# Low-rank stage of an RWKV branch merged into the stage behind it

## The chip, the cores and the metric

The kernel runs on one core of a Trainium2 chip. The metric is the device time of one execution in microseconds: 4272.42 us, the median of three runs (4266.43 to 4279.12). The engines are called as the profile calls them: PE multiplies matrices and transposes, PEld is its loading of weights, DVE, ACT and POOL work on vectors, SP issues the transfers between HBM and the on-chip memory. All arithmetic of the stretch around the change is in float32.

## The reference, cut to what matters

Two layers run over 128 context and 512 latent tokens with the same weights. Each has a mixer of three branches (mLSTM, differential attention, RWKV-7) and a routed expert layer. What the change touches is the input of the RWKV branch:

```python
def centred_shift_mix(z, mu):
    zp = jnp.pad(z, ((0, 0), (1, 1), (0, 0)))
    zs = 0.5 * (zp[:, :-2] + zp[:, 2:])
    return z + mu * (zs - z)

def rwkv_branch(u_rw, lp, S0):            # u_rw is mixed by centred_shift_mix before
    r, k, v, wd, ad, gd = split_sizes(u_rw, (RW_W, RW_W, RW_W, 2 * RW_LORA_W, 2 * RW_LORA_A, RW_LORA_G))
    w_raw = lp['rw_w0'] + jnp.einsum('bldr,drc->bldc', jnp.tanh(wd.reshape(bsz, n, 2, RW_LORA_W)), lp['rw_w_up'])
    w = jnp.exp(-DECAY_SCALE * jax.nn.sigmoid(w_raw))
    a = jax.nn.sigmoid(lp['rw_a0'] + jnp.einsum('bldr,drc->bldc', ad.reshape(bsz, n, 2, RW_LORA_A), lp['rw_a_up']))
    g = jax.nn.sigmoid(gd) @ lp['rw_g_up']
    kk = k * lp['rw_kk_s']; kk = kk * lax.rsqrt(jnp.sum(kk * kk, -1, keepdims=True) + 1e-12)
    kt = k[:, :, None] * (1.0 + (a - 1.0) * lp['rw_ka'])
    kka = kk[:, :, None] * a
    ...                                    # two scans (forward, backward) with r, w, kk, kka, kt, v; norm; y * g
```

So receptance r, keys k and values v are each a projection of the 1024 channels to 512, done by the kernel for one pair of heads (128 columns) at a time. Decay, rate and gate go through a low-rank step: one projection to three groups of 128 columns for all heads, a mix with the neighbouring tokens, a tanh or sigmoid, and an up-projection for each head pair.

## The kernel before

A layer is a row of stages. In a stage each engine has a program of its own, written out in order; engines meet by semaphores, and a barrier of all engines ends the stage. The stages around the change are `attention_heads`, `rwkv_lora`, `rwkv_heads` and `merge`, called by `layer` in this order. hT holds the normalised tokens, transposed: 8 blocks of 128 channels by 640 tokens. A projection of 128 columns is done in two halves of 320 tokens, each 8 products in one bank of PSUM (`ps`). The profile counts two PE instructions for each float32 product.

**Attention** (L938 and on) runs over 4 heads of 5 token tiles. SP's program for head h (L945) asks for the caches of h, waits until h is projected, asks for the weights of h + 1 into the same buffer `w_da`, and stores v and k. At head 3 it asks instead for the low-rank weights `w_lora` into `g.w_rw` (L956). At the end PE does the transposes of the last probabilities (L1074), the products with the values (L1088), and `turn_back` (L1041), which transposes the normed output after DVE and POOL have normed it; DVE's scaling into yT (L1208) ends the stage.

**rwkv_lora** (L1444) projects the three low-rank groups (L1470, 96 PE instructions, banks 0 to 5), copies them with ACT into `lora_z` (L1484), mixes them on DVE (`shift_mix`, L1418 to L1420) and applies tanh to the first and sigmoid to the third. When the six halves are done, SP asks for the weights of head 0 into the same buffer `g.w_rw` (L1457); when they are there, PE projects receptance and keys of head 0 (`project_rkv`, L1431).

**rwkv_heads** (L1506) first prepares head 0: up-projections (`ups`, L1649) for the rates (UPA) and decays (UPW), the sums of squared keys (`norm_sums`, L1658), values (`project`, L1639), then the first pair products (`pair_a`, L1727 to L1729, and `pair_b`, L1737) for chunk 0. Small results go through two shared banks of PSUM, 0 and 7, in the order that `uses` lists; the next use of a bank waits until the last one has been taken. Then a loop runs over 20 chunks, 5 for each head pair: per chunk an inverse is built by squares (L1761), fourth powers (L1768), third powers (L1776, L1777, which need DVE's sum with the unit matrix, L2328) and three levels of updates; ACT copies between the steps (L2047, L2051, L2059), works out the exponents for the next chunk (L2035 to L2037), and in the gaps the projections for the next head are done (`beside`).

ACT's functions live in tables: where one is needed that is not loaded, the program has an ACT_TABLE_LOAD ahead of it.

Of the kernel before, what the change touches and what calls it, by code (L numbers as in the profile page):

```python
# [885 lines left out]
def attention_heads(nc, g, l):  # L886

    NK = NT + 1
    with ExitStack() as mem:
# [48 lines left out]
        with stage(nc, "cache_k_loaded0", "cache_k_loaded1", "cache_v_loaded0", "cache_v_loaded1", "proj_ready", "v_ready", "ss_ready", "mean_ready", "inv_ready", "qk_ready",  # L938
# [7 lines left out]
            def _(sp):  # L946
                for h in range(H):
# [12 lines left out]
                    sp.dma_start(g.outs["k"][l, h], qk[:, h % 2, 0, 2:4].rearrange("p m d -> p (m d)")).then_inc(st.k_stored, 16)  # L960
                sp.wait_ge(st.v_stored, 16 * H)
# [34 lines left out]
            def _(pe):  # L996
# [56 lines left out]
                for T in range(H * NT):  # L1053
# [35 lines left out]
                    i.then_inc(st.o_ready, 1)  # L1089
                turn_back(H - 1)  # L1090

# [331 lines left out]
def project_rkv(nc, g, pe, n, q, banks, ready, taken, arrived=None):  # L1423

    if q == 0:
        if n == 0:
            pe.wait_ge(g.w_rw_loaded, arrived)
        if 2 <= n < 4:
            pe.wait_ge(taken, n)
    for k in range(4 * q, 4 * q + 4):  # L1430
        m = nc.tensor.matmul(g.ps[:, banks[n % 2], 0:HALF], g.w_rw[:, k, n // 2, :], g.hT[:, k, half(n % 2)], start=k == 0, stop=k == KB - 1)  # L1431
    if q == 1:
        m.then_inc(ready, 1)


def take_rkv(nc, g, act, lane, n, banks, ready, taken):

    act.wait_ge(ready, n % 4 + 1)
    for part, of, to in PIECES:
        if part == n % 2:  # L1440
            lane(nc.scalar.copy(g.z[:, n // 2, to], g.ps[:, banks[part], of]), taken)


def rwkv_lora(nc, g, l):  # L1444


    with ExitStack() as mem:
        def sb(name, shape):
            return mem.enter_context(nc.sbuf_tensor(name, shape, F32))
        w = g.w_rw  # L1450
        z = sb("lora_z", [P, 3, PAD])
        tmp = sb("lora_tmp", [P, PAD])
        with stage(nc, "zero_ready", "rkv_zeroed", "proj_ready", "z_ready", "mixed", "rkv_ready", "rkv_taken", "mu_ready", "act_chain", "dve_chain") as st, nc.Block() as block:
            @block.sync
            def _(sp):
                sp.wait_ge(st.proj_ready, 6)
                sp.dma_start(w[:], g.ins["w_rw"][l, 0]).then_inc(g.w_rw_loaded, 16)  # L1457

            @block.gpsimd
            def _(pool):  # L1460
                nc.gpsimd.memset(g.z[:], 0.0).then_inc(st.rkv_zeroed, 1)
                nc.gpsimd.memset(g.src[:], 0.0).then_inc(st.rkv_zeroed, 1)

            @block.tensor
            def _(pe):
                arrived = pe.snap(l * (16 * (H + 1)) + 16)
                pe.wait_ge(g.w_rw_loaded, arrived)
                for n in range(6):
                    for k in range(KB):
                        m = nc.tensor.matmul(g.ps[:, n, 0:HALF], w[:, k, n // 2, :], g.hT[:, k, half(n % 2)], start=k == 0, stop=k == KB - 1)  # L1470
                    m.then_inc(st.proj_ready, 1)
                arrived = pe.snap(l * (16 * (H + 1)) + 32)
                for n in range(4):
                    for q in range(2):
                        project_rkv(nc, g, pe, n, q, (6, 7), st.rkv_ready, st.rkv_taken, arrived)

            @block.scalar
            def _(act):
                lane = Lane(act, st.act_chain)
                act.wait_ge(st.zero_ready, 1)  # L1480
                for s in range(3):
                    for part, src, dst in PIECES:
                        act.wait_ge(st.proj_ready, 2 * s + part + 1)
                        lane(nc.scalar.copy(z[:, s, dst], g.ps[:, 2 * s + part, src]), st.z_ready)  # L1484
                for s, f in ((0, ACT.Tanh), (2, ACT.Sigmoid)):
                    act.wait_ge(st.mixed, s + 1)
                    lane(nc.scalar.activation(g.loraT[:, s, INNER], g.loraT[:, s, INNER], f))
                act.wait_ge(st.rkv_zeroed, 2)
                for n in range(4):
                    take_rkv(nc, g, act, lane, n, (6, 7), st.rkv_ready, st.rkv_taken)  # L1490

            @block.vector
            def _(dve):
                lane = Lane(dve, st.dve_chain)
                v = nc.vector
                lane(v.memset(z[:], 0.0))
                lane(v.memset(g.loraT[:], 0.0), st.zero_ready)
                mu = g.col[:, COL["mu_lora"][0]:COL["mu_lora"][1]]
                lane(v.tensor_scalar(g.mu[:, 0], mu, 0.5, None, ALU.mult))
                lane(v.tensor_scalar(g.mu[:, 1], mu, -1.0, 1.0, ALU.mult, ALU.add))  # L1500
                for s in range(3):
                    dve.wait_ge(st.z_ready, 3 * (s + 1))
                    shift_mix(nc, lane, z, s, g.loraT[:, s], g.mu[:, 0, s:s + 1], g.mu[:, 1, s:s + 1], tmp, st.mixed)


def rwkv_heads(nc, g, l):  # L1506
# [20 lines left out]
    with ExitStack() as mem:  # L1527
# [43 lines left out]
        vt = room[:, 28 * P:38 * P].rearrange("p (b t c) -> p b t c", b=2, t=NT)  # L1571
        turn = lambda part, d: hh[part ^ d]
        flat = lambda t: t.rearrange("p j s d t -> p (j s d t)")

        with stage(nc, "up_loaded0", "up_loaded1", "state_loaded0", "state_loaded1", "zeroed", "side_ready0", "side_ready1", "side_taken0", "side_taken1",
# [40 lines left out]
            def _(pool):  # L1616
                nc.gpsimd.memset(states, 0.0).then_inc(st.zeroed, 1)
# [3 lines left out]
            def _(pe):  # L1621
# [8 lines left out]
                def project(h, i, q):  # L1630
                    which, p = {K: (1, 0), K + 1: (1, 1), R: (0, 0), R + 1: (0, 1), V: (2, 0), V + 1: (2, 1)}[i]
                    bank = g.ps[:, 7 * (i % 2), 0:HALF]
                    if q == 0:
                        side(h, i)
                        if i == K:
                            arrived = pe.snap(l * (16 * (H + 1)) + 16 * (h + 3))
                            pe.wait_ge(g.w_rw_loaded, arrived)
# [5 lines left out]
                def ups(h, i):  # L1643
                    for i in (i, i + 1):
                        kind, p = int(i < UPG), (i - (UPA if i < UPG else UPW)) // 2
                        rows = hh[i % 2]
                        if i == UPA:
# [3 lines left out]
                def up_gate(h):  # L1651
                    for i in (UPG, UPG + 1):
# [228 lines left out]
                ups(-1, UPA)  # L1881
                ups(-1, UPA + 2)
# [61 lines left out]
            def _(act):  # L1944
# [31 lines left out]

                def roots(h):
# [879 lines left out]
```

## Time and profile before

| | |
|---|---|
| median of 3 runs | 4272.42 us (4266.43 to 4279.12) |
| profiled execution | 4278.05 us, span 4276.1 us |
| mean granted clock of PE | 0.926 of 2.4 GHz |
| busy over the span | PE 86%, PEld 56%, DVE 38%, ACT 22%, POOL 5% |
| low-rank stage, layer 1 | from 593.9 us; RWKV stage from 649.3; first chunk of its loop from 679.7 |

The profile is one execution. A row of the timeline names its start, its length, the engine, the source line, output and inputs, how many instructions were merged into the row, and in brackets how long the engine was idle before and whose instruction ended that. The granted clock is a share of 2.4 GHz; 0.50 is 1.2 GHz.

### The profile page before, as it was taken

How to read it: one execution, taken by the hardware profiler on the slowest of the kernel's cores; microseconds unless marked ns; L12 is line 12 of the kernel's file. 1: busy time of each engine (PE TensorE's matmuls, PEld its weight loads, DVE VectorE, ACT ScalarE, POOL GpSimd, SP SyncE). 2: the span in 40 equal slices, each digit the busy share in tenths (PEclk: the TensorE clock that was granted, in tenths of full speed). 3: DMA queues.
4: the chain of work that ended last, by engine and by line, in shares of the span. 5: the costliest groups of instructions: out<-in, count | busy, mean ns of one | idle time of the engine just before them, and what ended most of it. 6: DMA issues, size and time to landing. Idle time of an engine off the chain costs nothing. (4 is left out here: it accounts for less than half of the span.)

```text
span 4276.1 us, 83734 instructions
## 1 busy us (share of the span) xinstructions
PE 3680.5 (86%) x35496; PEld 2385.0 (56%) x35496; DVE 1632.4 (38%) x3984; ACT 923.0 (22%) x2150; POOL 221.0 (5%) x224
## 2 busy tenths in 40 slices
PE   4887878998799959999958878789886999599998
PEld 2674546666688724444336745466665886244443
DVE  1445535656532241111124545366665222411111
ACT  2222222333321110000022212233333210100000
POOL 0001100000000001111100011000000000011110
PEclk8998978999999979999979989789998999799999
DMA  5400100000032149999853010000001321599997
GB/s 229 178 6 19 35 31 22 20 19 4 3 131 69 52 178 364 391 395 397 327 233 140 5 36 34 19 18 20 19 4 35 108 67 45 218 378 397 393 393 298
DMA packets 86977, 612.54 MB, mean 143 GB/s; under 512 B 14133, under 2 KB 26421, under 8 KB 52293
## 3 DMA queue, kind: packets, MB, share of 16 engines
q1 hardware_dynamic: 74308, 584.02, 34.9%
q0 software_dynamic: 12288, 23.07, 2.5%
q8 instruction: 284, 4.65, 0.4%
q14 instruction: 97, 0.79, 0.1%
HBM read 581.33 MB, written 30.97 MB: 143 GB/s over the span
## 5 line engine op out<-in xcount | busy, mean ns | idle before, releaser
L2583 PE MATMUL ps<-expert_w,expert_xT 128*64 128x512 f32 x2048 | 458.0, 600 | 3.3 <-DVE expert_xT L2672 3.3
L2583 PEld LDWEIGHTS ps<-expert_w,expert_xT 128*64 128x64 f32 x2048 | 142.1, 138 | 288.7 <-issue 283.1
L1314 PE MATMUL ps<-merge_h_high,merge_w_high 128*128 128x320 f32 x768 | 261.7, 341 | 19.5 <-DVE merge_h_low L1378 19.5
L1007 PE MATMUL ps<-w_da,hT 128*128 128x384 f32 x640 | 228.8, 510 | 16.5 <-PEq L129 13.1
L1315 PE MATMUL ps<-merge_h_low,merge_w_high 128*128 128x320 f32 x768 | 239.6, 312 | 0.0
L1316 PE MATMUL ps<-merge_h_high,merge_w_low 128*128 128x320 f32 x768 | 239.2, 311 | 0.0
L2588 PE MATMUL ps<-expert_w,expert_xT 128*32 128x256 f32 x4096 | 234.3, 380 | 0.0
L2583 PE MATMUL ps<-expert_w,expert_hT_l 128*64 128x512 f32 x1024 | 226.8, 595 | 1.0 <-ACT expert_hT_l L2657 1.0
L1321 PE MATMUL ps<-yT,merge_w 128*128 128x320 f32 x768 | 222.1, 432 | 0.0
L1639 PE MATMUL ps<-hT,w_rw 128*128 128x320 f32 x640 | 216.5, 466 | 0.3
L2588 PEld LDWEIGHTS ps<-expert_w,expert_xT 128*32 128x32 f32 x4096 | 126.5, 110 | 128.8 <-issue 51.9
L1007 PEld LDWEIGHTS ps<-w_da,hT 128*128 128x128 f32 x640 | 123.5, 200 | 100.0 <-issue 24.0
L1321 PEld LDWEIGHTS ps<-yT,merge_w 128*128 128x128 f32 x768 | 141.3, 189 | 45.9
L2654 ACT ACTIVATE expert_sig_l<-ps 128x512 f32<-128x512 f32 x32 | 19.1, 597 | 670.2 <-PE ps L2583 670.2
L1314 PEld LDWEIGHTS ps<-merge_h_high,merge_w_high 128*128 128x128 f32 x768 | 146.4, 191 | 27.7 <-DVE merge_w_low L1371 20.2
L2677 DVE TENSOR_TENSOR expert_sig_l<-expert_sig_l,ps 128x512 f32<-128x512 f32 x32 | 22.0, 688 | 356.1 <-ACT expert_sig_l L2654 356.1
L2059 ACT COPY rw_XX<-ps 128x256 f32<-128x256 f32 x240 | 89.4, 373 | 307.8 <-PE ps L1786 303.5
L1315 PEld LDWEIGHTS ps<-merge_h_low,merge_w_high 128*128 128x128 f32 x768 | 146.3, 191 | 7.4
L1316 PEld LDWEIGHTS ps<-merge_h_high,merge_w_low 128*128 128x128 f32 x768 | 146.1, 190 | 0.0
L2583 PEld LDWEIGHTS ps<-expert_w,expert_hT_l 128*64 128x64 f32 x1024 | 70.6, 137 | 135.1 <-issue 128.0
L1333 PE MATMUL ps<-merge_w,mergedT 128*128 128x512 f32 x320 | 137.7, 592 | 0.0
L1639 PEld LDWEIGHTS ps<-hT,w_rw 128*128 128x128 f32 x640 | 113.4, 195 | 40.7 <-issue 3.9
(424 smaller groups left out, 6420.4 us busy)
## 6 DMA issues: line engine op xcount, KB each, us to landing
expert_w<-in_w_expert SPq DMA_DIRECT2D x192, 2048.0 KB, 18.7
w_mod_ring<-in_w_mod SPq DMA_DIRECT2D x32, 1024.0 KB, 7.0
merge_w<-in_w_merge SPq DMA_DIRECT2D x48, 512.0 KB, 3.7
w_mod_first<-in_w_mod SPq DMA_DIRECT2D x8, 2048.0 KB, 13.6
w_ml<-in_w_ml SPq DMA_DIRECT2D x6, 2048.0 KB, 7.5
w_da<-in_w_da SPq DMA_DIRECT2D x8, 1536.0 KB, 6.7
w_rw<-in_w_rw SPq DMA_DIRECT2D x8, 1536.0 KB, 6.3
merge_w<-in_w_merge SPq DMA_DIRECT2D x48, 256.0 KB, 4.0
```

The lines of the kernel that those rows point to most:

```text
L1007: m = nc.tensor.matmul(g.ps[:, bank_of(h, t), 0:3 * P], g.hT[:, k, tile(t)], w[:, k, :], start=k == 0, stop=k == KB - 1)
L1314: nc.tensor.matmul(bank, high[:, k], xh, start=q == 0 and k == 0, stop=False)
L1315: nc.tensor.matmul(bank, high[:, k], xl, start=False, stop=False)
L1316: m = nc.tensor.matmul(bank, rest[:, k], xh, start=False, stop=q == 1 and k == 3)
L1321: m = nc.tensor.matmul(g.ps[:, 2 * (n % 4) + 1, 0:HALF], w[:, u, 4 * b + k, :], g.yT[:, H * b + k, half(p)], start=k == 0, stop=k == H - 1)
L1333: m = nc.tensor.matmul(g.ps[:, n % 4, :], mT[:, k, tile(t)], out_weights(c, k), start=k == 0, stop=k == KB - 1)
L1639: m = mm(bank, w[:, k, which, :], g.hT[:, k, half(p)], start=k == 0, stop=k == KB - 1)
L2059: lane(s.copy(all_x[:, :, part], got_x[:, :, part]), st.x_taken)
L2583: m = mm(g.ps[64 * n:64 * n + 64, bank, :], lhs, w[:, j, kk, 512 * n:512 * n + 512], start=first, stop=last)
L2588: m = mm(g.ps[32 * n:32 * n + 32, bank, 0:256], lhs, w[:, j, kk, 256 * n:256 * n + 256], start=first, stop=last)
L2654: lane(nc.scalar.activation(sig_l[:], g.ps[:, H1L, :], ACT.Sigmoid), st.sig_ready)
L2677: lane(v.tensor_tensor(sig_l[:], sig_l[:], g.ps[:, H1L, :], ALU.mult))
```

## The change

The stage `rwkv_lora` goes, and its work is put into the two stages around it. The low-rank weights get the room of the mLSTM weights (`g.w_ml`, no longer used by then), so the weights of head 0 and the low-rank weights are both requested in attention at head 0, behind its stores. The key products of head 0 are done in attention's tail: two before the last value products, nine before `turn_back`, five behind it. The RWKV stage starts with four of the six low-rank halves, then norm sums, decay up-projections, receptance, rate up-projections, the other two low-rank halves, and the values, whose second half comes between `pair_a` and `pair_b`. The third low-rank mix is done by DVE ahead of the mix of the values, and its sigmoid by ACT in chunk 1 of the loop. POOL clears only the edges of the padded tiles.

```diff
@@ attention_heads, SP, for each head h
-                    else:
-                        sp.dma_start(g.w_rw[:], g.ins["w_lora"][l]).then_inc(g.w_rw_loaded, 16)
...
+                    if h == 0:
+                        sp.dma_start(g.w_rw[:], g.ins["w_rw"][l, 0]).then_inc(g.w_rw_loaded, 16)
+                        sp.dma_start(lora_weights(g), g.ins["w_lora"][l]).then_inc(g.w_lora_loaded, 16)
@@ attention_heads, PE
+                    if T + 1 == H * NT:
+                        pe.wait_ge(g.w_rw_loaded, pe.snap(l * (16 * H) + 16))
+                        pe.wait_ge(st.prob_ready, 2 * T + 2)
+                        early_keys(nc, g, 0, range(2))
...
                         i = nc.tensor.matmul(g.ps[:, 6, 0:P], probT[:, b], val[:, h % 2, 0 if t == 0 else b + 1], start=b == 0, stop=b == nb - 1)
                     i.then_inc(st.o_ready, 1)
+                early_keys(nc, g, 0, range(2, KB))
+                early_keys(nc, g, 1, range(3))
                 turn_back(H - 1)
+                early_keys(nc, g, 1, range(3, KB))
@@ in place of project_rkv, take_rkv and rwkv_lora
+def lora_weights(g):
+    return g.w_ml[:].rearrange("p k a b -> p (k a b)")[:, 0:KB * 3 * P].rearrange("p (k a b) -> p k a b", k=KB, a=3)
+def early_keys(nc, g, p, ks):
+    for k in ks:
+        nc.tensor.matmul(g.ps[:, 7 * p, 0:HALF], g.w_rw[:, k, 1, :], g.hT[:, k, half(p)], start=k == 0, stop=k == KB - 1)
@@ rwkv_heads
-            return [12, 13, 14, 15, 10, 11, 18, 19, 20, 21, 22, 23]
+            return [10, 11, 18, 19, 20, 21, 6, 7, 12, 13, 14, 15, 22, 23]
@@ rwkv_heads, POOL
+                ends = lambda t: t[:, :, 0:PAD:PAD - 1]
+                for t in (z, g.loraT, src):
+                    nc.gpsimd.memset(ends(t), 0.0).then_inc(st.pads, 1)
+                nc.gpsimd.memset(z[:, :, P + 1:P + 3], 0.0).then_inc(st.pads, 1)
+                for t in lora_z:
+                    nc.gpsimd.memset(t[:, 0:PAD:PAD - 1], 0.0).then_inc(st.pads, 1)
+                    nc.gpsimd.memset(t[:, P + 1:P + 3], 0.0).then_inc(st.pads, 1)
@@ rwkv_heads, PE
+                def lora(n):
+                    if n == 0:
+                        pe.wait_ge(g.w_lora_loaded, pe.snap(l * 16 + 16))
+                    for k in range(KB):
+                        m = mm(g.ps[:, 1 + n, 0:HALF], lora_weights(g)[:, k, n // 2, :], g.hT[:, k, half(n % 2)], start=k == 0, stop=k == KB - 1)
+                    m.then_inc(st.lora_ready, 1)
...
-                ups(-1, UPA)
-                ups(-1, UPA + 2)
+                for n in range(4):
+                    lora(n)
+                pe.wait_ge(st.early_taken, 2)
                 norm_sums(-1)
                 ups(-1, UPW)
                 ups(-1, UPW + 2)
-                for p in range(2):
-                    for q in range(4):
-                        project(-1, V + p, q)
+                for q in range(4):
+                    project(-1, R, q)
+                for q in range(4):
+                    project(-1, R + 1, q)
+                ups(-1, UPA)
+                ups(-1, UPA + 2)
+                lora(4)
+                lora(5)
+                for q in range(4):
+                    project(-1, V, q)
+                pe.wait_ge(st.z_ready, 9)
                 for d in range(2):
                     pair_a(0, d)
+                for q in range(4):
+                    project(-1, V + 1, q)
                 for d in range(2):
                     pair_b(0, d)
@@ rwkv_heads, ACT, chunk 1 of head 0
+                        if gap == 0 and not h:
+                            act.wait_ge(st.mixed, 3)
+                            lane(s.activation(g.loraT[:, 2, INNER], g.loraT[:, 2, INNER], ACT.Sigmoid), st.lora_done)
@@ rwkv_heads, ACT, ahead of the loop
-                sigmoids(-1, UPA)
-                sigmoids(-1, UPA + 2)
+                ...                        # copies of the early keys into z
+                take_lora(0)
+                act.wait_ge(st.mixed, 1)
+                lane(s.activation(g.loraT[:, 0, INNER], g.loraT[:, 0, INNER], ACT.Tanh), st.lora_done)
+                take_lora(1)
                 roots(-1)
                 sigmoids(-1, UPW)
                 sigmoids(-1, UPW + 2)
+                take_z(-1, R)
+                take_z(-1, R + 1)
+                sigmoids(-1, UPA)
+                sigmoids(-1, UPA + 2)
                 exponents(0)
+                take_lora(2)
@@ rwkv_heads, DVE, ahead of the loop
                 parameters(0)
+                dve.wait_ge(st.pads, 10)
+                dve.wait_ge(st.early_taken, 2)
                 mix(0, 1)
                 square_k(0)
+                mix_lora(0)
+                mix_lora(1)
+                for part in range(4):
+                    inverse_norm(0, part)
+                keys(0, 0)
+                decays(0)
+                sums(0)
+                z_there(0, R)
+                z_there(0, R + 1)
                 mix(0, 0)
                 rates(0)
...
                 mask_b(0)
+                mix_lora(2)
                 mix_v(0)
```

## Rows read from the trace of the kernel before

**Rows 1.** Groups by line: busy us, mean ns, idle before and its end.

```profile
L1431 PE MATMUL ps<-hT,w_rw 128*128 128x320 f32 x128 | 38.6, 466 | 12.8 <-DMA w_rw<-in_w_rw 12.8
...
L1649 PE MATMUL ps<-loraT,rw_up 64*128 64x322 f32 x128 | 42.9, 558 | 26.9 <-ACT rw_sq L1980 9.5 <-DMA rw_up<-in_w_up 8.5 <-ACT rw_lw L1966 7.0
```

**Rows 2.** Windows: us, busy PE, PEld, DVE, ACT, POOL; granted clock; DMA, GB/s.

```profile
598.00:602.00 4.00, 4.00 (x16) 2.81 (x16) 0.34 (x2) 0.59 (x2) 0.00 (x0) 1.00 0.00 0
...
658.00:662.00 4.00, 2.31 (x5) 0.99 (x4) 3.08 (x4) 2.92 (x4) 0.00 (x0) 0.50 0.00 0
```

**Rows 3.** Timeline, first chunk: start us, length us, engine, line.

```profile
676.56 0.30 PE L1729 MATMUL ps<-rw_ar,rw_bk 64*64 64x64 f32 x8
...
678.56 0.67 PE L1737 MATMUL ps<-rw_ar,rw_bk 64*64 64x128 f32 x16 [1.70 <-DVE x L2308]
...
683.38 0.48 PE L1776 MATMUL ps<-rw_near_eye,rw_first 64*64 64x64 f32 x4
```

**Rows 4.** Timeline, low-rank stage: the block and one mix.

```profile
593.88 28.07 PE L1470 MATMUL ps<-hT,w_rw 128*128 128x320 f32 x96 [2.48 <-PEq L129]
...
597.77 23.66 PEld L1470 LDWEIGHTS ps<-hT,w_rw 128*128 128x128 f32 x88 [0.20 <-issue]
...
605.34 0.83 DVE L1418 TENSOR_TENSOR lora_tmp<-lora_z 128x642 f32<-128x642 f32 x1 [6.95 <-ACT lora_z L1484]
...
606.79 0.89 DVE L1420 SCALAR_TENSOR_TENSOR loraT<-lora_z,rw_mu,lora_tmp 128x642 f32<-128x642 f32 x1
```

**Rows 5.** Timeline, attention's tail.

```profile
580.66 1.24 PE L1074 MATMUL ps<-const,da_prob 128*128 128x128 f32 x5 [1.89 <-DVE da_prob L1193]
...
582.73 2.50 PE L1088 MATMUL ps<-da_v,da_probT 128*128 128x128 f32 x10 [0.82 <-ACT da_probT L1134]
...
590.07 1.33 PE L1045 MATMUL ps<-const,da_o 128*128 128x128 f32 x5 [4.84 <-DVE da_o L1203]
591.51 1.14 DVE L1208 TENSOR_SCALAR yT<-ps,da_lam 128x512 f32<-128x512 f32 x2 [1.50 <-PE ps L1045]
```

**Rows 6.** Timeline, head of the RWKV stage, PE.

```profile
651.84 0.85 PE L1649 MATMUL ps<-loraT,rw_up 64*128 64x322 f32 x4 [4.24 <-DMA rw_up<-in_w_up]
...
653.37 2.00 PE L1649 MATMUL ps<-loraT,rw_up 64*128 64x322 f32 x4 [0.67 <-ACT rw_a L1966]
...
655.80 2.51 PE L1658 MATMUL ps<-rw_sq,const 128*128 128x322 f32 x4 [0.43 <-DVE rw_sq L2153]
...
664.75 11.24 PE L1639 MATMUL ps<-hT,w_rw 128*128 128x320 f32 x32
```

**Rows 7.** Timeline, head of the RWKV stage, DVE from rates to factors.

```profile
658.15 0.83 DVE L2164 TENSOR_SCALAR rw_a<-rw_a 128x1288 f32<-128x1288 f32 x1
...
659.84 4.76 DVE L2159 RECIPROCAL rw_sq<-rw_sq 128x161 f32<-128x161 f32 x4 [0.85 <-ACT rw_sq L1980]
...
673.97 0.42 DVE L2289 TENSOR_TENSOR rw_bk<-rw_kb,rw_ex 128x256 f32<-128x256 f32 x1
```

**Rows 8.** Timeline, low-rank stage, ACT: the table load and the sigmoid.

```profile
624.98 1.28 ACT L1487 ACT_TABLE_LOAD   x1 [1.75 <-DVE loraT L1420]
626.28 0.74 ACT L1487 ACTIVATE loraT<-loraT 128x642 f32<-128x642 f32 x1
```

**Rows 9.** Timeline, chunk 1 of the loop, ACT.

```profile
708.20 0.59 ACT L2051 COPY rw_XX<-ps 128x512 f32<-128x512 f32 x1 [2.22 <-PE ps L1777]
...
710.84 0.78 ACT L2059 COPY rw_XX<-ps 128x256 f32<-128x256 f32 x2 [0.48 <-PE ps L1786]
```

**Rows 10.** Transfers (KB each, us to landing); then the timeline.

```profile
da_kT<-in_cache_k SPq DMA_DIRECT2D x8, 64.0 KB, 2.5
...
out_v<-da_v SPq DMA_DIRECT2D x8, 64.0 KB, 6.3
...
380.43 0.36 SPq L950 DMA_DIRECT2D da_kT<-in_cache_k  x1
...
438.21 0.80 PE L1035 MATMUL ps<-da_kT,da_qT 64*128 64x128 f32 x4
```

More of the change, by code:

```diff
@@ L1420, in shift_mix @@
     lane(v.scalar_tensor_tensor(out=out[:, INNER], in0=z[:, s, INNER], scalar=mu_rest, in1=tmp[:, INNER], op0=ALU.mult, op1=ALU.add), signal)
[L1423 to L1433, printed above, removed]
@@ L1436, in take_rkv @@
[L1436 to L1503, printed above, removed]
@@ L1571, in rwkv_heads @@
         vt = room[:, 28 * P:38 * P].rearrange("p (b t c) -> p b t c", b=2, t=NT)
+        lora_z = [room[:, 0:PAD], room[:, 6 * P:6 * P + PAD], y[:].rearrange("p b t c -> p (b t c)")[:, 0:PAD]]
         turn = lambda part, d: hh[part ^ d]
         flat = lambda t: t.rearrange("p j s d t -> p (j s d t)")
-        with stage(nc, "up_loaded0", "up_loaded1", "state_loaded0", "state_loaded1", "zeroed", "side_ready0", "side_ready1", "side_taken0", "side_taken1",
+        with stage(nc, "lora_ready", "z_ready", "mixed", "lora_done", "early_taken", "pads", "up_loaded0", "up_loaded1", "state_loaded0", "state_loaded1", "zeroed", "side_ready0", "side_ready1", "side_taken0", "side_taken1",
                    "prm_ready", "sq_ready", "root_taken", "keys_ready", "v_mixed",
@@ L1646, in ups @@
                         rows = hh[i % 2]
-                        if i == UPA:
+                        if h < 0 and i in (UPA, UPW):
+                            pe.wait_ge(st.mixed if i == UPA else st.lora_done, 2 if i == UPA else 1)
+                        if i == (UPW if h < 0 else UPA):
                             pe.wait_ge(up_loaded[(h + 1) % 2], 16 * ((h + 1) // 2 + 1))
                         mm(side(h, i)[:, 0:PHALF], up[rows, (h + 1) % 2, kind, :], g.loraT[rows, kind, phalf(p)], start=True, stop=True).then_inc(side_ready[i % 2], 1)
+                def lora(n):
[4 more added lines that the diff above has]
+                    m.then_inc(st.lora_ready, 1)
                 def up_gate(h):
+                    if h == 0:
+                        pe.wait_ge(st.lora_done, 2)
                     for i in (UPG, UPG + 1):
@@ L1975, in take_z, with take_lora @@
                     taken(h, i, s.copy(z[:, which, to], got[:, of_]))
+                def take_lora(which):
+                    for part, of_, to in PIECES:
+                        act.wait_ge(st.lora_ready, 2 * which + part + 1)
+                        lane(s.copy(lora_z[which][:, to], g.ps[:, 1 + 2 * which + part, of_]), st.z_ready)
                 def roots(h):
@@ L2075, in take_sk @@
                     lane(s.copy(sk[:, part].rearrange("p j c -> p (j c)"), g.ps[:, 5, P:2 * P]), st.sk_taken)
-                sigmoids(-1, UPA)
-                sigmoids(-1, UPA + 2)
+                for part in range(2):
+                    pieces = [(of_, to) for p, of_, to in PIECES if p == part]
+                    for i, (of_, to) in enumerate(pieces):
+                        lane(s.copy(z[:, 1, to], g.ps[:, 7 * part, of_]), st.early_taken if i + 1 == len(pieces) else None)
+                take_lora(0)
+                act.wait_ge(st.mixed, 1)
+                lane(s.activation(g.loraT[:, 0, INNER], g.loraT[:, 0, INNER], ACT.Tanh), st.lora_done)
+                take_lora(1)
                 roots(-1)
@@ L2143, in mix, with mix_lora @@
                     shift_mix(nc, lane, z, s, src[:, 1 + s], prm[:, h % 2, 12 + s:13 + s], prm[:, h % 2, 15 + s:16 + s], tmp, signal)
+                def mix_lora(which):
+                    zl, out = lora_z[which], g.loraT[:, which]
+                    dve.wait_ge(st.z_ready, 3 * (which + 1))
+                    lane(v.tensor_tensor(tmp[:, INNER], zl[:, 0:PAD - 2], zl[:, 2:PAD], ALU.add))
+                    lane(v.tensor_scalar(tmp[:, INNER], tmp[:, INNER], g.mu[:, 0, which:which + 1], None, ALU.mult))
+                    lane(v.scalar_tensor_tensor(out=out[:, INNER], in0=zl[:, INNER], scalar=g.mu[:, 1, which:which + 1], in1=tmp[:, INNER], op0=ALU.mult, op1=ALU.add), st.mixed)
                 def mix_k(h):
@@ L2379, in take_output @@
                             lane(v.tensor_copy(yt, got), st.out_taken)
+                mu = g.col[:, COL["mu_lora"][0]:COL["mu_lora"][1]]
+                lane(v.tensor_scalar(g.mu[:, 0], mu, 0.5, None, ALU.mult))
+                lane(v.tensor_scalar(g.mu[:, 1], mu, -1.0, 1.0, ALU.mult, ALU.add))
                 parameters(0)
+                dve.wait_ge(st.pads, 10)
+                dve.wait_ge(st.early_taken, 2)
                 mix(0, 1)
                 square_k(0)
+                mix_lora(0)
[7 more added lines that the diff above has]
+                z_there(0, R + 1)
                 mix(0, 0)
                 rates(0)
-                for part in range(4):
-                    inverse_norm(0, part)
-                for part in range(3):
-                    keys(0, part)
-                decays(0)
-                sums(0)
-                for part in range(3, 6):
+                for part in range(1, 6):
                     keys(0, part)
@@ L2730, in hybrid_step @@
         g.w_da_loaded = mem.enter_context(nc.semaphore("w_da_loaded"))
+        g.w_lora_loaded = mem.enter_context(nc.semaphore("w_lora_loaded"))
         g.w_rw_loaded = mem.enter_context(nc.semaphore("w_rw_loaded"))
```

5 lines of the change are left out of this document (2 added, 3 removed).

## The prediction

> **What bounds the kernel now.** I read PE: first the list of groups by line with the idle time before each and what ended it; then busy time and granted clock by windows of 4 us; then the timeline of all engines from the end of attention to the first chunk of the RWKV loop. PE is the busiest engine over the whole span, but that average says nothing of this stretch. The list of groups shows two waits that no arithmetic needs, summed over the two layers: 12.8 us for the weights of head 0, requested only when the low-rank projections have finished with the buffer that both share, and 8.5 us for the up-projection weights, requested at the head of the next stage [rows 1]. The windows show a second loss: in dense blocks PE is granted its full 2.4 GHz (1.00), in the thin stretch of four-instruction groups it is at 1.2 GHz (0.50) [rows 2]. So what can be won is PE idle and half-clock time. The matrix work stays as it was, and the one figure to work out is when PE can start the third powers of chunk 0, from where the RWKV loop goes on as before.
>
> In layer 1 that point is 683.38 [rows 3]; the low-rank block starts at 593.88 [rows 4]. It takes 89.5 us. The sums in rows 1 are twice what layer 1 shows, so I work out one layer and double it.
>
> **The attention tail.** The diff puts the 16 key products of head 0 (32 PE instructions, two to each float32 product) into the tail, where PE has little to do. Prices: 88 weight loads of the dense block run in 23.66 us, 0.27 us an instruction at full clock; the first eight of that block take the other 4.4 us, 0.54 each at half clock [rows 4].
> Four instructions go between the transposes that end at 581.9 and the value products that began at 582.73 [rows 5]. PE is at half clock there, so they take 2.1 us, to 584.0, and hold the value products up by 1.3 us. Those took 2.50 us at half clock; the longer busy stretch should bring PE to full clock during them, and I take 1.7 (bounds 1.25 and 2.50). They end at 585.7, 0.5 us later than before.
> Eighteen instructions go into the gap of 4.84 us before the transposes of 590.07 [rows 5]. At full clock they take 18 x 0.27 = 4.84 us, the gap itself, so the norm of the outputs on DVE and POOL hides them; at half clock they take 9.7 and the transposes wait 4.9.
> The last ten come behind these transposes, beside DVE's two scalings that end at 592.65 [rows 5]. Transposes to 591.3 (half of 1.33 at full clock), then 2.7: PE ends at 594.0. The stage now ends with PE, 1.35 us later than it did with DVE. That is my cost; the bounds are 0 and 10.2 (all at half clock: 586.5 + 9.7 + 1.3 + 5.4 = 602.9).
>
> **The new head of the RWKV stage.** The end of one stage, its barrier, two memsets of DVE and the two waits go. The up weights, waited for 4.2 us before, are now needed 17 us after their request. From the start of the stage, along PE:
> (1) Low-rank projections 0 to 3, 64 instructions: 17.2 us. The tail ahead is busy, so I take full clock; a cold start adds 2.1. Beside it ACT copies the early keys, DVE does the parameters, the key mix, its squares and the first low-rank mix (2.34 us, from 605.34 to 607.68 [rows 4]). That is ready after about 12 us; the 5 us left cover the ten small memsets of POOL and whatever they hold up on DVE.
> (2) Norm sums, roots and the decay up-projections wait for ACT in turn. Before, from the start of the sums (655.80) to the release of the next projection (664.75) was 8.95 us, with both table loads in it [rows 6]. The order within is the same: 8.95, of which at most 3 could go if PE were at full clock.
> (3) Receptance, 32 instructions. The 32 of the same shape at 664.75 took 11.24 us, coming from the same thin stretch [rows 6]: 11.24, or 8.6 all at full clock.
> (4) The rate up-projections: 1.52 us between two rounds, then 0.85 for four instructions [rows 6], and 0.1 for the copy of receptance ahead of them: 2.5.
> (5) Low-rank projections 4 and 5 and the first half of the values, 48 instructions: 12.9. With (4) they cover DVE. Its work from rates to factors took 16.2 us before, of which 4.8 are reciprocals that now come earlier [rows 7]; with receptance's mix of 2.34 it needs at most 13.8 of the 15 us. Without this cover PE would wait here.
> (6) First pair products 0.9 (675.99, where the values end, to 676.86 [rows 3, 6]), second half of the values 16 x 0.27 = 4.3. DVE's masks lie beside them.
> (7) From the second pair products to the third powers was 683.38 - 678.56 = 4.82 us [rows 3], set by DVE: mask, value mix, eye sum. The diff puts the third low-rank mix between them, 2.34 us that nothing hides: 7.16.
> Sum: 17.2 + 8.95 + 11.24 + 2.5 + 12.9 + 0.9 + 4.3 + 7.16 = 65.15 us, against 89.5. The layer wins 89.5 - 65.15 - 1.35 = 23.0 us at this point.
>
> **The sigmoid in the loop.** It leaves the old stage, where PE was waiting for weights beside it, for ACT's queue in chunk 1 of head 0, ahead of the copy of the third powers. Queued behind it are that copy, the exponents and the next inverse's copies, on which PE waits. A load of 1.28 us and 0.74 us of sigmoid [rows 8] go into the 2.22 us that ACT idled before that copy [rows 9]. The exponents that follow need their own table back: another 1.28 us, behind which stands a copy that had waited 0.48 us for PE [rows 9]. It comes 0.8 us late, and I charge 0.8 (bounds 0 and 2.56).
> "ScalarE: Activation LUTs", section What ACT_TABLE_LOAD costs, of the Trainium skill puts a switch at about 2.66 us, 1.28 of load and 1.38 of drain. The trace agrees on the 1.28; the idle before this load is booked to DVE [rows 8], and no row separates a drain. By the page, as an estimate, the two switches in chunk 1 would cost 2.8 us more in each layer, and the forecast would come out 5.6 us higher.
>
> **The moved transfers.** Both loads of 1.5 MB are now issued by SP at head 0, behind the load of the next attention weights. A 64 KB store that stands behind such a load lands after 6.3 us, a 64 KB load on a free queue after 2.5 [rows 10]: what is issued later lands later. So the two put some 12.6 us ahead of the caches of head 1, issued from 380.43 on, with first scores at 438.21 [rows 10]: hidden. Only if they shared the transfer engines with the load ahead of them would PE wait for that one, at most 6.3 us a layer. I take 0.
>
> **Sum.** 23.0 - 0.8 = 22.2 us a layer, 44.4 in two. The profiled execution took 4278.05 us (span 4276.1), so it would take 4233.7. It lies 5.6 us above the median of the three runs, 4272.42; from that median the forecast is 4228 us.
>
> **The rivals.**
> A. A table switch costs more than its load. The idle of 1.75 us before the load in rows 8 would hold part of it. In chunk 1 the first switch has 0.2 us of slack and the second none: at most 3.3 us a layer, 4235 us. For it: the load seen follows idle time. Against: that idle has a releaser of its own. The page above speaks for it.
> B. The tail stays at half clock. The stage ends 10.2 instead of 1.35 us late, 8.85 more a layer: 4246 us. For it: the four-instruction groups there run at half clock up to the end [rows 5]. Against: PE idled between them, and the change fills that.
> C. The transfers collide with the attention weights ahead: 6.3 a layer, 4241 us. Against: rows 10.
> D. Half clock through the tail and all of (1): B and 64 x 0.27 = 17.3 more, 26.15 a layer against 22.2: 4280 us, no change. Against: the dense block in rows 2 is at 1.00.
> E. Slower: PE stays at half clock over the whole merged stretch. Of its 212 instructions my sum has 24 at half clock; 180 more at 0.27 are 48.6 us, 26.4 more than the 22.2 won: 4325 us. It decides from 82 such instructions on (22.2 / 0.27). For it: a stretch at 0.50 in rows 2. Against: the 32 instructions at 664.75 need 11.24 us and not 17.3, so PE came to full clock within that block [rows 6].
> F. The waits only move: DVE, not PE, is last in (5) and (6). It would have to be 24 us later, for which I find no work; I put it with D.
>
> **How the numbers follow.** The forecast 0.60, A 0.13, B 0.11, C 0.06, D and F 0.06, E 0.04. 0.3%, 12.8 us, is about what a measurement of this kernel can tell from no change. Forecast, A, B and C are faster by more: 0.90; D and F make 0.06, E 0.04. Low end: the half-clock prices of (2) and (3) and the tail's 1.35 gone, 7 us a layer, and runs that scatter by 6: 4208. High end: B with A, or with a cold start in (1), and scatter: 4256.
>
> **What would show it.** Right: no PE wait for weights between attention and the loop; key products in the gap before the last transposes; the low-rank block at 1.00 from its start; the stage starting some 1.3 us later and third powers some 66.5 us after the old start; table loads in chunk 1 ahead of the sigmoid and of the exponents. Wrong: a granted clock of 0.50 in the block, PE waiting for DVE's factors, a wait in the projections of head 1 in attention, or a chunk 1 grown by over 3 us.

## The result, and the profile after

| | us, median (lowest to highest) | runs |
|---|---|---|
| before, on the same chip | 4275.77 (4266.43 to 4280.71) | 4 |
| after | 4228.54 (4223.32 to 4230.36) | 4 |

The ratio is 0.989, 95% interval 0.9872 to 0.9907: 47.2 us faster, where 44.4 were forecast. The profiled execution of after took 4227.3 us (span 4225.4, against 4276.1).

TensorE is the profile's PE, VectorE its DVE, ScalarE its ACT. To see where the time went, I divide both spans at three points of each layer: the last probability transposes of attention, the start of chunk 2 and the start of chunk 19 of the loop (the row of `rw_near` 64x64, x32). What lies between the last two is called chunks 2 to 19 below. TensorE's work is edited only between the last transposes and chunk 2; the two loads are asked for ahead of that, in attention at head 0.

| stretch, us | before | after | difference |
|---|---|---|---|
| start of the run to the last transposes of layer 1 | 580.66 | 578.79 | -1.87 |
| to chunk 2, layer 1 (edited) | 145.93 | 121.74 | -24.19 |
| chunk 2 to chunk 19, layer 1 | 418.05 | 415.72 | -2.33 |
| to the last transposes of layer 2 | 1559.07 | 1561.70 | +2.63 |
| to chunk 2, layer 2 (edited) | 146.00 | 121.77 | -24.23 |
| chunk 2 to chunk 19, layer 2 | 418.03 | 416.09 | -1.94 |
| to the end | 1008.41 | 1009.58 | +1.17 |

The edited stretches give 48.4 us. The others move by up to 2.6 us either way, the loop from chunk 2 to 19 without any edit in it; what that is, experiments 5 to 9 ask.

TensorE's timeline in the tail of attention, layer 1 (start, length, what it waited for in brackets), answers to [rows 5]:

```profile
578.79 1.23 PE L1075 MATMUL ps<-const,da_prob 128*128 128x128 f32 x5 [1.89 <-DVE da_prob L1201]
579.82 2.34 PE L1439 MATMUL ps<-hT,w_rw 128*128 128x320 f32 x4
581.95 1.48 PE L1093 MATMUL ps<-da_v,da_probT 128*128 128x128 f32 x10
583.26 5.01 PE L1439 MATMUL ps<-hT,w_rw 128*128 128x320 f32 x18
588.26 0.77 PE L1046 MATMUL ps<-const,da_o 128*128 128x128 f32 x5
588.87 2.86 PE L1439 MATMUL ps<-hT,w_rw 128*128 128x320 f32 x10
```

The three groups at line 1439 are the early keys. The gap of 4.84 us before the last transposes is gone: 18 key instructions fill it (5.01 us), and these transposes take 0.77 us instead of 1.33. The head of the merged stage answers to [rows 3], [rows 4] and [rows 6]:

```profile
592.73 17.49 PE L1601 MATMUL ps<-hT,w_ml 128*128 128x320 f32 x64 [1.00 <-PEq L129]
610.06 1.25 PE L1613 MATMUL ps<-rw_sq,const 128*128 128x322 f32 x4
612.82 1.27 PE L1595 MATMUL ps<-loraT,rw_up 64*128 64x322 f32 x4 [1.51 <-ACT rw_sq L1951]
615.57 1.69 PE L1595 MATMUL ps<-loraT,rw_up 64*128 64x322 f32 x4 [1.48 <-ACT rw_lw L1932]
617.20 10.20 PE L1583 MATMUL ps<-hT,w_rw 128*128 128x320 f32 x32
627.33 2.96 PE L1595 MATMUL ps<-loraT,rw_up 64*128 64x322 f32 x8
630.21 8.88 PE L1601 MATMUL ps<-hT,w_ml 128*128 128x320 f32 x32
...
643.33 0.34 PE L1682 MATMUL ps<-rw_ar,rw_bk 64*64 64x64 f32 x8
...
648.69 0.67 PE L1692 MATMUL ps<-rw_ar,rw_bk 64*64 64x128 f32 x16
...
655.55 0.48 PE L1731 MATMUL ps<-rw_near_eye,rw_first 64*64 64x64 f32 x4 [3.06 <-DVE rw_near_eye L2320]
```

The low-rank block begins at 0.27 us an instruction. TensorE's waits from the tail to chunk 1 (us in total, times, longest) hold no transfer any more, against [rows 1]; those not shown are of 1.0 us and less:

```profile
PE ps L1731 <- DVE rw_near_eye L2320: 3.1, 1, 3.1
PE ps L1075 <- DVE da_prob L1201: 1.9, 1, 1.9
PE ps L1595 <- ACT rw_sq L1951: 1.5, 1, 1.5
PE ps L1595 <- ACT rw_lw L1932: 1.5, 1, 1.5
```

Windows (busy PE, PEld, DVE, ACT, POOL, then granted clock) of the tail, the block, the receptance and chunk 0, against [rows 2]:

```profile
584.00:588.00 4.00, 4.00 (x16) 2.66 (x14) 2.25 (x3) 0.00 (x0) 1.36 (x2) 1.00 0.00 0
596.00:600.00 4.00, 4.00 (x16) 2.83 (x15) 3.64 (x5) 0.59 (x2) 0.00 (x0) 1.00 0.25 66
616.00:620.00 4.00, 4.00 (x10) 2.17 (x9) 3.86 (x5) 1.14 (x3) 0.00 (x0) 0.57 0.00 0
656.00:660.00 4.00, 3.18 (x60) 3.02 (x58) 1.75 (x7) 1.61 (x4) 0.00 (x0) 0.50 0.02 4
```

So the tail behind its first four key instructions (2.34 us, where 2.1 were charged at the lower clock) and the block run at 2.4 GHz; behind the two waits of 1.5 us, and in chunk 0 behind the wait of 3.06, the granted clock falls to the lower level for a while.

### The profile page after: what moved, and what is told of

It reads as the page before. It is cut to its first block and busy times, and to the rows that moved or that the text cites. A ratio compares the mean times of both kernels' runs of the same rounds, so it can differ in the third digit from the quotient of the medians.

```text
span 4225.4 us, 83708 instructions
## 1 busy us (share of the span) xinstructions
PE 3662.4 (87%) x35496; PEld 2374.0 (56%) x35496; DVE 1626.6 (38%) x3980; ACT 924.7 (22%) x2152; POOL 213.8 (5%) x240
## 5 line engine op out<-in xcount | busy, mean ns | idle before, releaser
L1583 PE MATMUL ps<-hT,w_rw 128*128 128x320 f32 x704 | 231.8, 459 | 0.0
L1008 PEld LDWEIGHTS ps<-w_da,hT 128*128 128x128 f32 x640 | 123.4, 200 | 99.9 <-issue 23.8
L1322 PEld LDWEIGHTS ps<-merge_h_high,merge_w_high 128*128 128x128 f32 x768 | 146.0, 190 | 27.8 <-DVE merge_w_low L1379 20.4
L1583 PEld LDWEIGHTS ps<-hT,w_rw 128*128 128x128 f32 x704 | 124.2, 193 | 44.1 <-issue 2.4
```

What stands on the lines that cost most here:

```text
L1008: m = nc.tensor.matmul(g.ps[:, bank_of(h, t), 0:3 * P], g.hT[:, k, tile(t)], w[:, k, :], start=k == 0, stop=k == KB - 1)
L1322: nc.tensor.matmul(bank, high[:, k], xh, start=q == 0 and k == 0, stop=False)
L1583: m = mm(bank, w[:, k, which, :], g.hT[:, k, half(p)], start=k == 0, stop=k == KB - 1)
```

## The experiments

Each was timed beside the kernel before (4274 to 4277 us, medians). Beside its time I give the edited stretch, last transposes to chunk 2 in layers 1 and 2; after has 121.7 and 121.8.

**1. Own rooms and early loads alone, on the kernel before.**

```diff
-                        sp.dma_start(g.w_rw[:], g.ins["w_lora"][l]).then_inc(g.w_rw_loaded, 16)
+                    if h == 0:
+                        sp.dma_start(g.w_rw[:], g.ins["w_rw"][l, 0]).then_inc(g.w_rw_loaded, 16)
+                        sp.dma_start(lora_weights(g), g.ins["w_lora"][l]).then_inc(g.w_lora_loaded, 16)
```

> The kernel before with one part of the change alone: low-rank weights in a room of their own, both loads asked for at head 0 of attention; stages, order and clears as before. Theory (the waits and the clock add up as in the sum): the 6.3 us wait goes and the receptance and key block follows the low-rank block without a gap, so it starts at full clock and also loses its 2.1 us of half clock: 8.4 us a layer, about 17 of 4276: 4259 us. Rival (the wait was only the last of several that end together, ACT's sigmoid and copies would take its place): 0 to 2 us a layer, 4272 to 4276 us.

Measured: 4250.81 us (4249.15 to 4253.36), ratio 0.9948 (0.9931 to 0.9964); stretch 135.9 and 135.1, so 10.1 and 10.9 won. TensorE's projections of receptance and keys in the kernel before, then its rows in this run:

```profile
628.27 19.32 PE L1431 MATMUL ps<-hT,w_rw 128*128 128x320 f32 x64 [6.33 <-DMA w_rw<-in_w_rw]
```

```profile
618.04 17.39 PE L1432 MATMUL ps<-hT,w_rw 128*128 128x320 f32 x64
639.54 1.44 PE L1649 MATMUL ps<-loraT,rw_up 64*128 64x322 f32 x4 [4.11 <-DMA rw_up<-in_w_up]
...
652.82 10.23 PE L1639 MATMUL ps<-hT,w_rw 128*128 128x320 f32 x32
```

The wait of 6.3 us for `w_rw` is gone, and with it more than itself: the 64 projections take 17.39 us instead of 19.32, because TensorE no longer comes to them from a wait. The up weights are still waited for. The 32 value instructions take 10.23 us instead of 11.24 [rows 6] although they come from the same thin groups as before: the granted clock rises 2.8 us into them, in the kernel before 4.8 us. Chunk 0 is 0.9 us shorter. In the profiled execution layer 2's unedited chunks 2 to 19 took 4.5 us less than before (413.5 against 418.0), so the time of this run, 23.4 us under before, is not the edit's alone.

**2. The key products back in the head of the stage** (after, without the three calls of `early_keys` in the tail, all 32 instructions at the start of the stage).

> The changed kernel with the early keys taken out of attention's tail and put at the head of the RWKV stage, ahead of the low-rank projections. Theory (PE's time fills the head, and the keys were hidden in the tail): 32 instructions at 0.27 us come back, 8.6 us, and since the tail leaves PE at half clock the first eight take 2.1 more; the tail ends 0.7 earlier: 10 us a layer slower than the changed kernel, 4248 us, start of the stage to third powers 73 us instead of 62.8. Rival (the head is bound by ACT and DVE, not PE): under 3 us a layer, 4229 to 4234 us.

Measured: 4247.21 (4244.59 to 4251.89), ratio 0.9939 (0.9922 to 0.9955); stretch 132.0 and 132.0, 10.2 us a layer more than after.

```profile
587.83 1.33 PE L1046 MATMUL ps<-const,da_o 128*128 128x128 f32 x5 [4.84 <-DVE da_o L1204]
591.63 10.88 PE L1432 MATMUL ps<-hT,w_rw 128*128 128x320 f32 x32 [2.48 <-PEq L129]
```

```profile
580.00:584.00 4.00, 2.50 (x10) 2.21 (x10) 0.44 (x1) 0.80 (x2) 0.00 (x0) 0.50 0.00 0
```

The gap of 4.84 us is back, the tail is at the lower clock, and the keys cost 10.88 us where they stand. In the tail they had cost 0.72. It works as forecast, and is with experiment 1's 10.1 and 10.9 us one of the two large parts of the gain. What is left of the 24.2 us, some 4, was not tried alone: the wait of 4.24 us for the up weights and the end of a stage are gone, and the sigmoid in the loop is paid.

**3. Low-rank projections 4 and 5 moved up behind 0 to 3** (`for n in range(6): lora(n)`, the two later calls gone): the same work without the cover for VectorE.

> The changed kernel with low-rank projections 4 and 5 moved up, directly behind 0 to 3, so that they no longer lie beside DVE's work from rates to factors. Theory (step 5: they cover DVE): the factors are ready 10.5 us after the receptance block ends, PE then has only 7.3 us of work until it needs them and waits 3.3 us for DVE in front of the first pair products; about 6 to 7 us over both layers: 4235 us. Rival (PE's total is all that counts, order is free): no wait, 4228 us.

Measured: 4234.99 (4233.82 to 4238.37), ratio 0.9911 (0.9894 to 0.9927); stretch 126.4 and 126.4, 4.6 us more than after.

```profile
624.42 10.77 PE L1583 MATMUL ps<-hT,w_rw 128*128 128x320 f32 x32
...
645.74 0.49 PE L1682 MATMUL ps<-rw_ar,rw_bk 64*64 64x64 f32 x8 [3.03 <-DVE rw_bk L2279]
```

TensorE waits 3.03 us for VectorE's last factor, where 3.3 was expected. The rest is longer work: behind that wait the pair products (0.5 us a group instead of 0.3) and the second half of the values (5.31 instead of 4.57), ahead of it the sums and decay up-projections (0.5 more) and the receptance (10.77 instead of 10.20); chunk 0 gives 1.0 back. So the work of step (5) does cover VectorE.

**4. The value mix and the third low-rank mix moved into chunk 0**, behind VectorE's copy of the third powers.

```diff
-                mix_lora(2)
-                mix_v(0)
...
+                    if c == 0:
+                        mix_v(0)
+                        mix_lora(2)
```

> The changed kernel with DVE's value mix and third low-rank mix moved from ahead of the loop into chunk 0, behind the sum for the fourth power, where DVE waits for PE some 5 us. Theory (step 7: these two mixes are what PE waits 3.06 us for ahead of the third powers, and that idle time costs half clock behind it): second pair products to third powers falls from 6.9 to about 3.7 us, PE does not wait there, and chunk 0 keeps its clock: 4 to 5 us a layer, 4219 us. Rival (the mixes are then late for the value transposes and their wait only moves): 0 to 1 us a layer, 4227 to 4229 us.

Measured: 4220.51 (4216.83 to 4222.54), ratio 0.9872 (0.9856 to 0.9888); stretch 118.5 and 119.2.

```profile
655.01 0.34 PE L1731 MATMUL ps<-rw_near_eye,rw_first 64*64 64x64 f32 x4
...
657.45 0.34 PE L1739 MATMUL ps<-rw_near,rw_XX 64*64 64x64 f32 x4 [1.28 <-DVE rw_near L2324]
...
659.83 0.99 PE L1624 MATMUL ps<-const,rw_src 128*128 128x128 f32 x4 [1.18 <-DVE rw_src L1428]
```

The wait of 3.06 us before the third powers is gone, and they take 0.34 us a group instead of 0.48. New waits of 1.28 and 1.18 us take part of it back: chunk 0 goes from 27.1 to 23.8 us in both layers, 3.3 won where 4 to 5 were expected. The stretches win 3.3 and 2.6 us; the 8.0 of the time are 2.1 more, no more than stretches without an edit move. So step (7) was rightly seen as VectorE's, and the third mix need not stand there.

**5. The gate without table loads**: tanh of half the argument on ScalarE, `x 0.5 + 0.5` on VectorE.

```diff
-lane(s.activation(g.loraT[:, 2, INNER], g.loraT[:, 2, INNER], ACT.Sigmoid), st.lora_done)
+lane(s.activation(g.loraT[:, 2, INNER], g.loraT[:, 2, INNER], ACT.Tanh, scale=0.5), st.lora_done)
```

> The gate's sigmoid of chunk 1 is written as a tanh of half the argument on ScalarE and one multiply-add (x 0.5 + 0.5) on VectorE, so ScalarE needs neither of the two table loads there (1.28 us each in the trace of the changed kernel). Theory, that the two loads cost 0.80 us a layer because the copies behind them are late by that much for TensorE: 1.6 us under the changed kernel's 4228.5, so 4226 to 4228. Rival, that each load drains ScalarE for longer than its row (rival A): 5 us under it, about 4223. Rival, that nothing waits for ScalarE there, or that the added VectorE step takes the place of the loads: no change, 4228 to 4230.

Measured: 4220.31 (4218.08 to 4222.93), ratio 0.9875 (0.986 to 0.989); stretch 120.9 and 120.9. ScalarE in chunk 1 of after, against [rows 9]:

```profile
679.15 1.28 ACT L1982 ACT_TABLE_LOAD   x1
680.44 0.74 ACT L1982 ACTIVATE loraT<-loraT 128x642 f32<-128x642 f32 x1
681.35 0.58 ACT L2025 COPY rw_XX<-ps 128x512 f32<-128x512 f32 x1 [0.16 <-PE ps L1732]
681.95 1.28 ACT L2009 ACT_TABLE_LOAD   x1
683.25 0.20 ACT L2009 ACTIVATE rw_half_exp<-rw_half_tot 128x2 f32<-128x2 f32 x1
```

and without the loads:

```profile
676.94 0.74 ACT L1982 ACTIVATE loraT<-loraT 128x642 f32<-128x642 f32 x1
679.12 0.59 ACT L2025 COPY rw_XX<-ps 128x512 f32<-128x512 f32 x1 [1.45 <-PE ps L1732]
```

The stretch gains 0.81 and 0.86 us: the price of 0.80, not a drain. Yet the time fell by 8.2 us, more than any of the three expectations; by the time alone the drain would have looked nearest. By the same points, 2.2 us lie ahead of the edit, in the start of the run, and 2.4 and 2.7 us in chunks 2 to 19, which the edit does not touch (413.3 us in both layers). There chunk 2 took 27.12 us instead of 28.43. Its longest wait is the same in both and ends 20.4 us into the chunk:

```profile
PE ps L1613 <- DVE rw_bonus L2187: 2.4, 1, 2.4
```

but the clock from 20 to 24 us into the chunk, behind this wait, is not the same, first after, then this kernel:

```profile
720.53:724.53 4.00, 3.57 (x40) 2.49 (x40) 1.32 (x4) 0.00 (x0) 0.00 (x0) 0.72 0.00 0
```

```profile
717.48:721.48 4.00, 3.58 (x65) 2.59 (x65) 1.76 (x4) 0.32 (x2) 0.00 (x0) 1.00 0.02 4
```

The same wait of 2.4 us is followed by the lower clock in one kernel and not in the other.

**6. Low-rank projection 4 in two halves, put into the two waits for ScalarE.**

```diff
                 norm_sums(-1)
+                lora(4, range(4))
                 ups(-1, UPW)
+                lora(4, range(4, KB))
                 ups(-1, UPW + 2)
...
-                lora(4)
```

> Low-rank projection 4 (16 products of 0.27 us, 4.4 us) is issued in two halves of 2.2 us in the two places where TensorE waits 1.51 and 1.48 us for ScalarE's roots and rate logs, instead of behind the receptance. Theory, that step (2) is a chain on ScalarE in which TensorE is merely idle: both waits go, the chain is late by 1.3 us, the work behind it is 4.4 us shorter, 3.0 us less a layer, 4222 to 4223. VectorE's last factor then has 5.5 - 4.4 + 1.3 = 2.4 us of cover left, so pair_a still does not wait. Rival, that what follows is bound by VectorE's chain and not by TensorE's work: pair_a waits about what was won, 4228.

Measured: 4217.33 (4214.79 to 4218.87), ratio 0.9866 (0.9851 to 0.9881); stretch 116.0 and 116.0, 5.8 us less than after.

```profile
611.33 2.31 PE L1601 MATMUL ps<-hT,w_ml 128*128 128x320 f32 x8
...
614.32 2.42 PE L1601 MATMUL ps<-hT,w_ml 128*128 128x320 f32 x8
616.67 1.06 PE L1595 MATMUL ps<-loraT,rw_up 64*128 64x322 f32 x4
618.18 8.88 PE L1583 MATMUL ps<-hT,w_rw 128*128 128x320 f32 x32 [0.45 <-ACT rw_lw L1934]
```

```profile
616.00:620.00 4.00, 3.55 (x14) 2.09 (x13) 3.90 (x4) 1.90 (x4) 0.00 (x0) 1.00 0.00 0
```

Nearly twice the 3.0 expected. The waits are filled but for 0.45 us ahead of the receptance, and the clock stays at 1.00 where after had 0.57, so the receptance takes 8.88 us instead of 10.20 and the second up-projections 1.06 instead of 1.69. Chunk 0 is 0.9 shorter as well.

**7. Experiments 4, 5 and 6 together.**

> Mixes moved into chunk 0 (8.0 us less in all when alone), the tanh gate and the filled root waits together, in the changed kernel. If the three lie at different places of the path they add: 8.0 + 1.6 + 6.0 = 15.6 us, about 4213 (4211 to 4216). If the shorter stretch leaves TensorE at its lower clock for longer in chunks 0 and 1, 2 to 4 us of it come back: 4217.

Measured: 4203.85 (4201.92 to 4206.5), ratio 0.9837 (0.9824 to 0.985), the fastest version: 24.7 us under after. Stretch 111.9 and 111.9, 9.86 and 9.90 less. The three alone gave 3.28 + 0.81 + 5.76 = 9.85 in layer 1: in the stretch they add up within 0.1 us. Another 4.5 us are chunks 2 to 19 (411.9 and 415.4, where after has 415.7 and 416.1): the two layers of this one execution, with the same instructions and equal stretches ahead, differ there by 3.5 us.

**8 and 9. A delay**: products of the low-rank block issued a first time ahead of it, their result overwritten (4 products in run 8, 8 in run 9).

```diff
+                    if n == 0:
+                        for k in range(4):
+                            mm(g.ps[:, 1, 0:HALF], lora_weights(g)[:, k, 0, :], g.hT[:, k, half(0)], start=k == 0, stop=k == 4 - 1)
```

> The changed kernel with four more products (4 x 0.27 = 1.1 us, their result is overwritten) ahead of the low-rank block of each layer, and nothing else. What is open: chunks 2 to 19 hold the same work in every kernel and yet took 415.7, 413.3, 414.8 and 411.9 us in layer 1 of the changed kernel, the tanh gate, the filled waits and the combination. Theory, that TensorE's clock after the short waits in them falls or not by when they come: the stretch from the last attention transposes to chunk 2 is 1.1 us longer (122.8), and chunks 2 to 19 change by something between -4 and +2 us although no instruction of them is touched. Rival, that the edits themselves reach into later chunks (a buffer freed earlier, a transfer started earlier): with no edit there, chunks 2 to 19 stay at 415.7 and 416.1 within 0.3, and the time is 4228.5 + 2.2 = 4230.7.

> The same with eight products, 2.2 us a layer. Theory, clock by the moment: the stretch to chunk 2 is 2.2 us longer (123.9) and chunks 2 to 19 again take another time than 415.7, not the same as with four products. Rival: 415.7 and 416.1 within 0.3, in all 4228.5 + 4.3 = 4232.8.

Measured: 4233.29 (4231.76 to 4235.52), ratio 0.9897 (0.9877 to 0.9918), and 4240.88 (4231.45 to 4246.65), ratio 0.992 (0.9899 to 0.9941).

```profile
592.58 2.42 PE L1602 MATMUL ps<-hT,w_ml 128*128 128x320 f32 x8 [1.00 <-PEq L129]
...
619.72 10.57 PE L1583 MATMUL ps<-hT,w_rw 128*128 128x320 f32 x32
```

The expectations missized the delay: a float32 product is two instructions, so it was 2.25 and 4.4 us a layer. The stretch grew by 3.2 in run 8 and 4.7 in run 9, in both layers; in run 8 the receptance took 10.57 us (11.21 in run 9) instead of 10.20, clock again. In sum chunks 2 to 19 give the rival its bound in run 8 (415.9 and 415.9) and not in run 9 (414.9 and 414.9). One by one they do not bear the rival out in either:

| chunk, layers 1 and 2, us | 6 | 9 | 11 |
|---|---|---|---|
| after | 25.76, 25.77 | 23.95, 23.68 | 25.77, 25.77 |
| run 8 | 27.31, 27.31 | 22.66, 22.66 | 27.22, 27.22 |
| run 9 | 27.21, 27.21 | 23.55, 23.55 | 25.77, 25.77 |

No instruction of these chunks differs. In chunk 6 TensorE waits 2.45 us for VectorE at the same place, 14.9 us into the chunk, and from 16 us on the clock differs. After:

```profile
818.87 0.44 PE L1820 MATMUL ps<-x,rw_ar 128*64 128x128 f32 x4 [2.45 <-DVE x L2359]
820.00:824.00 4.00, 4.00 (x78) 3.06 (x75) 3.18 (x11) 0.69 (x2) 0.00 (x0) 1.00 0.18 37
```

and run 8:

```profile
820.53 0.44 PE L1823 MATMUL ps<-x,rw_ar 128*64 128x128 f32 x4 [2.45 <-DVE x L2362]
821.60:825.60 4.00, 4.00 (x63) 3.05 (x62) 2.50 (x6) 0.00 (x0) 0.00 (x0) 0.63 0.18 37
```

Chunk 11 has the same wait and the same contrast. Chunk 9 is another matter. There after stands still for 1.88 us in the middle of a group of TensorE's instructions, a gap that the profile books to "issue", that is to nothing it shows. Run 8 has no such gap in layer 1 and one of 0.80 us in layer 2, but waits 1.94 and 1.04 us for VectorE later. So the added instructions did more there than delay, and this chunk does not speak for the clock alone.

After itself shows the effect without any edit. Its two layers agree chunk by chunk to 0.02 us up to chunk 8. In chunk 9 the gap is 1.88 us in layer 1 and 1.60 in layer 2, and behind the same wait of 2.37 us chunk 12 takes 28.32 us in layer 1 and 27.12 in layer 2: from 22.2 to 25.1 us into it the granted clock is 0.50 in the one and 1.00 in the other.

So a shift in time alone moves single chunks, by 1.2 us here and by 1.55 us in chunk 6 of run 8; which moments bring the lower clock is not shown. Each kernel has one trace, that of run 9 from the fastest of its four executions (4231.45 us, the others 4239.46 to 4246.65), so how far a sum over many chunks moves from one execution to the next is not shown either. That a shift explains the whole 2.4 us of experiment 5, where ScalarE's work in chunk 1 differs too, is read from the windows and not tested.

## Why the prediction was right, step by step

| step, layer 1, us | charged | measured |
|---|---|---|
| tail: stage starts later by | 1.35 | 0.72 |
| (1) low-rank 0 to 3 | 17.2 | 17.33 |
| (2) sums, roots, decay ups | 8.95 | 7.14 |
| (3) receptance | 11.24 | 10.13 |
| (4) rate ups | 2.5 | 2.88 |
| (5) low-rank 4, 5, half the values | 12.9 | 13.12 |
| (6) pair products, half the values | 5.2 | 5.36 |
| (7) to the third powers | 7.16 | 6.86 |
| rest of chunk 0 | 0 | 0.98 |
| chunk 1, the gate | 0.8 | 0.79 |
| won to chunk 2 | 22.2 | 24.19 |

The mechanism held: the waits for weights went, the gap in the tail took the keys, VectorE stayed behind cover (its last factor ended at 637.81 us, the pair products began at 643.33).

Steps (2) and (3) were charged too much, 2.9 us together. I had priced them from rows in which TensorE came from the thin stretch at the lower clock [rows 6]; here it came from 64 instructions at full clock, and the clock fell only behind both waits. The bounds I gave, 3 us for (2) and 8.6 us for (3) at full clock, contained it.

The 0.98 us in chunk 0 were not foreseen. I ended the sum at the third powers "from where the RWKV loop goes on as before"; but in after the wait before them is 3.06 us, the clock falls, and the chunk's first four instructions for the next head's projections take 2.15 us, where four of the same shape take 1.34 at full clock:

```profile
662.60 2.15 PE L1583 MATMUL ps<-hT,w_rw 128*128 128x320 f32 x4
```

Experiment 4 removes that wait and the chunk is 3.3 us shorter.

That the time came out within 1 us of the forecast is partly luck. The forecast counted from 4272.42 us, 3.4 below the median of before that the result has, and its 44.4 us are 4.0 less than the edited stretches gave and 2.8 less than the whole kernel did; the two deviations cancel. In rival E 212 less 24 instructions leave 188 and not 180, which makes that time some 4 us longer; nothing else rests on it.

Rival A fell. In after each load of 1.28 us starts 0.02 us or less behind the instruction ahead of it, and what follows starts 0.01 to 0.02 us behind the load; experiment 5 puts both loads at 0.8 us a layer. "ScalarE: Activation LUTs", section What ACT_TABLE_LOAD costs, of the Trainium skill states some 2.66 us a switch; the 1.28 of load agree with the rows, the drain of 1.38 shows in none of them here.

B and D fell with the windows (1.00 in the tail from 584 us on and in the block); experiment 2 shows the lower clock of B's tail, without the keys. C fell: the second load lands after 12.6 us,

```profile
w_ml<-in_w_lora SPq DMA_DIRECT2D x2, 1536.0 KB, 12.6
```

and TensorE's waits in head 1 of attention are in the same seven groups as before, to 0.1 us, none of them on a transfer. E and F need a clock of 0.50 or a VectorE that is last in (5) and (6), and neither is there.

## What to carry over

Put work that waits for nothing into the idle places of the busiest engine: its price there was 0.72 us, against 10.9 at the head of a stage, and a filled wait pays twice where the clock would fall behind it (5.8 us for 3.0 of waiting). Price a step by rows in which the engine came to it from the same kind of work, and follow the clock past the point where the sum ends. An edit worth under some 5 us in a kernel like this is judged in its own stretch between two fixed points of the trace, since stretches without an edit moved by up to 4.5 us each (chunks 2 to 19, layer 2, experiment 1 against before).

## What the runs showed of the hardware

A wait of TensorE of the same length in the same place is followed by the lower clock or not: 2.37 us in chunk 2 (0.72 against 1.00 in windows of 4 us, after and experiment 5), 2.45 us in chunk 6 (1.00 against 0.63, after and run 8), 2.37 us in chunk 12 in the two layers of after (0.50 against 1.00). In chunks 6 and 12 neither the instructions of the chunk nor the wait differ, only when it comes. The kernels with the same code there spread from 411.9 to 418.1 us over chunks 2 to 19. The Trainium skill ("TensorE: Matmul & The Clock Gate", section What's actually happening) has a kernel's count of slow products at its start vary with the phase of the chip's activity monitor. No run here was read for that count; what they show is a like dependence on the moment behind short waits in the middle of a kernel. The start of the run varies too: the last transposes of layer 1, with the same instructions of TensorE ahead of them in all eleven kernels, come between 576.4 and 581.3 us.

In chunk 9 TensorE stands still for 1.4 to 2.4 us in the middle of a group, with the gap booked to "issue", in both layers of before, after and experiments 1 to 7. In runs 8 and 9, which have a few more instructions ahead, it is 0.8 us once and otherwise absent. Its cause is open.
